# Pair sums of the compressed cache in the projection stage, and a triangular product from two rounded parts

### Which function is being tuned?

```
gather = lambda c: c[page_table].reshape((b, past) + c.shape[2:])
kc_all = jnp.concatenate([gather(c_ck), bi['kc']], axis=1)
vc_all = jnp.concatenate([gather(c_cv), bi['vc']], axis=1)
kcmp = rmsnorm(compress_blocks(kc_all, lp['nsa_pe_k'], lp['nsa_phi_k']), lp['nsa_kn_g'][0])
vcmp = compress_blocks(vc_all, lp['nsa_pe_v'], lp['nsa_phi_v'])
```

### What does the change do?

The row numbers for the compressed caches are computed in the projection stage. There GpSimd gathers each cache part in four pieces, two gathers ahead, adds them up between its copies for the first tiles, and writes the sums to DRAM; the second stage loads them. To make room, the last of the eight slices of the projection weight has a tensor of its own, which later holds the softplus parts. The softplus is rounded to F32R (high part), the remainder is a second F32R tensor (low part), and the triangular product is two F32R products in place of one F32 product. The softplus units have four PSUM banks in place of three, and ScalarE's last exponential of a unit comes one unit later.

```diff
-        arena = sb1("arena", [128, KD * NP1])
-        W1 = arena[:, :].rearrange("p (j n) -> p j n", j=KD)
+        arena = sb1("arena", [128, (KD - 1) * NP1])
+        tail = first_stages.enter_context(ExitStack())
+        W1_last = tail.enter_context(nc.sbuf_tensor("W1_last", [128, NP1], F32))
...
+        cmp_caches = [I[n][0].rearrange("n (s r) d -> (n s) (r d)", r=8) for n in ("cache_nsa_cmp_k", "cache_nsa_cmp_v")]
+        cmp_set = [TT[:, 0:4, 512:1024], OT[:, 4:8, 512:1024]]
...
             for c in range(NCH):
-                load(W1[:, :, c * CH:c * CH + CH], W1_d[:, :, c * CH:c * CH + CH], w_chunk_in[c])
+                load(W1_first[:, :, c * CH:c * CH + CH], W1_d[:, 0:KD - 1, c * CH:c * CH + CH], w_chunk_in[c])
+                load(W1_last[:, c * CH:c * CH + CH], W1_d[:, KD - 1, c * CH:c * CH + CH], w_chunk_in[c])
+            load(idx_c, RO_d, pt_in)
+            for s in range(4):
+                load(idx_pt[s:128:4, :], I["page_table"].rearrange("b j -> j b"), pt_in)
...
-            with pool.Fori(0, NT) as i:
+            G = nc.gpsimd
+
+            def cmp_gather(g):
+                if g >= 2:
+                    pool.wait_ge(cmp_half, 5 * (g - 1))
+                for q in range(4):
+                    G.indirect_dma_start(cmp_set[g % 2][:, q, :], None, cmp_caches[g % 2],
+                                         bass.IndirectOffsetOnAxis(ap=idx_cmp.bitcast(U32)[:, 4 * (g // 2) + q:4 * (g // 2) + q + 1], axis=0))\
+                     .then_inc(cmp_in[g % 2], 16)
+
+            def cmp_sum(g):
+                x = cmp_set[g % 2]
+                pool.wait_ge(cmp_in[g % 2], 64 * (g // 2 + 1))
+                at = 512 + 64 * (g % 8)
+                for n, (dst, a, b) in enumerate(((x[:, 0:2, :], x[:, 0:2, :], x[:, 2:4, :]), (x[:, 0, :], x[:, 0, :], x[:, 1, :]),
+                                                 (x[:, 0, 0:256], x[:, 0, 0:256], x[:, 0, 256:512]),
+                                                 (x[:, 0, 0:128], x[:, 0, 0:128], x[:, 0, 128:256]),
+                                                 (TT[:, 7 - g // 8, at:at + 64], x[:, 0, 0:64], x[:, 0, 64:128]))):
+                    G.tensor_tensor(dst, a, b, ALU.add).then_inc(cmp_half, 1)
+                    pool.wait_ge(cmp_half, 5 * g + n + 1)
+
+            pool.wait_ge(idx_ready, 1)
+            pool.wait_ge(kv_done, 2)
+            pool.wait_ge(xn_ready, 3)
+            cmp_gather(0)
+            cmp_gather(1)
+            for part in range(4):
+                if part:
+                    tile(part - 1)
+                for g in range(4 * part, 4 * part + 4):
+                    cmp_sum(g)
+                    if g + 2 < 2 * NB:
+                        cmp_gather(g + 2)
+            for a in range(2):
+                pool.dma_start(sums_d[:, a, :], TT[:, 7 - a, 512:1024]).then_inc(sums_out, 16)
+            pool.wait_ge(sums_out, 32)
+            with pool.Fori(3, NT) as i:
                 tile(i)
...
             mem_keys(1)
+            dve.wait_ge(pt_in, 80)
+            chain(V.tensor_scalar(idxf, idx_pt, 32.0, None, ALU.mult))
...
-        zbank = lambda u: bank((0, 1, 5)[u % 3])
+        zbank = lambda u: bank((0, 1, 4, 5)[u % 4])
...
-            sy.dma_start(idx_c, RO_d).then_inc(S2["pt_in"], 16)
-            for s in range(4):
-                sy.dma_start(idx_pt[s:128:4, :], I["page_table"].rearrange("b j -> j b")).then_inc(S2["pt_in"], 16)
-
+            sy.dma_start(small[:, SMALL - 1024:], sums_d.rearrange("p a x -> p (a x)")).then_inc(S2["sums_in"], 16)
...
-                    if x >= 3:
-                        pe.wait_ge(S2["a_ready"], x - 2)
+                    if x >= 4:
+                        pe.wait_ge(S2["a_ready"], x - 3)
...
-                    last = MM(zbank(v), K("negtri"), spu[v % 2], start=False, stop=True, skip_group_check=True)
+                    for part in (sp_hi, sp_lo):
+                        last = MM(zbank(v), negtri_r, part[v % 2], start=False, stop=(part is sp_lo), skip_group_check=True)
...
-                        act.wait_ge(S2["spA_ready"], u - 1)
+                        act.wait_ge(S2["R_ready"], u - 1)
...
-                v = u - 1
+                v = u - 2
                 if 0 <= v < len(units):
                     act.wait_ge(S2["tri_done"], v + 1)
...
-            dve.wait_ge(S2["pt_in"], 80)
-            chain(V.tensor_scalar(idxf, idx_pt, 32.0, None, ALU.mult))
...
+            V.tensor_copy(negtri_r, K("negtri")).then_inc(S2["tri_const"], 1)
...
+                    chain(V.scalar_tensor_tensor(zab[u % 2], zbank(u), 0.0, zab[u % 2], ALU.max, ALU.add))
                     if u >= 2:
                         dve.wait_ge(S2["tri_done"], u - 1)
-                    V.scalar_tensor_tensor(spu[u % 2], zbank(u), 0.0, zab[u % 2], ALU.max, ALU.add)\
-                        .then_inc(S2["spA_ready"], 1)
-                    dve.wait_ge(S2["spA_ready"], u + 1)
+                    chain(V.tensor_copy(sp_hi[u % 2], zab[u % 2]))
+                    V.tensor_tensor(sp_lo[u % 2], zab[u % 2], sp_hi[u % 2].bitcast(F32), ALU.subtract).then_inc(S2["spA_ready"], 1)
+                    if u >= 3:
+                        dve.wait_ge(S2["tri_done"], u - 1)
                     if kb == t:
-                        V.tensor_copy(Rsum[u % 3], spu[u % 2]).then_inc(S2["R_ready"], 1)
+                        V.tensor_copy(Rsum[u % 3], zab[u % 2]).then_inc(S2["R_ready"], 1)
                     else:
                         dve.wait_ge(S2["R_ready"], u)
-                        V.tensor_tensor(Rsum[u % 3], Rsum[(u - 1) % 3], spu[u % 2], ALU.add).then_inc(S2["R_ready"], 1)
+                        V.tensor_tensor(Rsum[u % 3], Rsum[(u - 1) % 3], zab[u % 2], ALU.add).then_inc(S2["R_ready"], 1)
...
```

More of the change, by code:

```diff
@@ L150, in row_offsets @@
     p = np.arange(128)[:, None]
-    return np.ascontiguousarray(np.concatenate([(p % 4) * 8 + np.arange(8)[None], p % 4], 1).astype(np.int32))
+    return np.ascontiguousarray(np.concatenate([(p % 4) * 8 + np.arange(8)[None], p % 4, (p % 4) * 4 + np.arange(4)[None]], 1).astype(np.int32))
 class Chain:
@@ L204, in build @@
         xm_d = nc.dram_tensor("normed_rows", [NCOL, D], F32).ap()
+        sums_d = nc.dram_tensor("block_sums", [128, 2, 512], F32).ap()
         slots_d = nc.dram_tensor("item_rows", [NITEM * IR, D], F32).ap()
@@ L232, in build @@
         idx_all = sb("page_rows", [128, 9 * NB], I32)
+        idx_cmp = sb("page_parts", [128, 4 * NB], I32)
         small = sb("small", [128, SMALL])
@@ L245, in build @@
         NGt = sb1("NGt", [128, NT, 12])
-        arena = sb1("arena", [128, KD * NP1])
-        W1 = arena[:, :].rearrange("p (j n) -> p j n", j=KD)
+        arena = sb1("arena", [128, (KD - 1) * NP1])
+        tail = first_stages.enter_context(ExitStack())
+        W1_last = tail.enter_context(nc.sbuf_tensor("W1_last", [128, NP1], F32))
+        W1_first = arena[:, :].rearrange("p (j n) -> p j n", j=KD - 1)
+        W1 = lambda j, at, w: W1_first[:, j, at:at + w] if j < KD - 1 else W1_last[:, at:at + w]
         wmem = TT[:, 0:4, :].rearrange("p a b -> p (a b)").rearrange("p (j n) -> p j n", j=KD)
@@ L326, in build @@
         first_in = [sem(f"first_in{n}") for n in range(3)]
+        pt_in, idx_ready, cmp_half, sums_out = (sem(n) for n in ("pages_in", "rows_ready", "sum_step", "sums_out"))
+        cmp_in = [sem(f"part_in{n}") for n in range(2)]
+        cmp_caches = [I[n][0].rearrange("n (s r) d -> (n s) (r d)", r=8) for n in ("cache_nsa_cmp_k", "cache_nsa_cmp_v")]
+        cmp_set = [TT[:, 0:4, 512:1024], OT[:, 4:8, 512:1024]]
+        idxf = OT[:, 7, 256:256 + NB]
+        idx_pt = OT[:, 7, 264:264 + NB].bitcast(I32)
+        idx_c = OT[:, 7, 272:272 + 13].bitcast(I32)
         w_chunk_in = [sem(f"w_chunk_in{n}") for n in range(5)]
@@ L648, in _ @@
             mem_keys(1)
+            dve.wait_ge(pt_in, 80)
+            chain(V.tensor_scalar(idxf, idx_pt, 32.0, None, ALU.mult))
+            for b in range(NB):
+                last = V.tensor_scalar(idx_all[:, 9 * b:9 * b + 8], idx_c[:, 0:8], idxf[:, b:b + 1], None, ALU.add)
+            chain(last)
+            chain(V.tensor_scalar(idxf, idx_pt, 4.0, None, ALU.mult))
+            for b in range(NB):
+                last = V.tensor_scalar(idx_all[:, 9 * b + 8:9 * b + 9], idx_c[:, 8:9], idxf[:, b:b + 1], None, ALU.add)
+            chain(last)
+            chain(V.tensor_scalar(idxf, idx_pt, 16.0, None, ALU.mult))
+            for b in range(NB):
+                last = V.tensor_scalar(idx_cmp[:, 4 * b:4 * b + 4], idx_c[:, 9:13], idxf[:, b:b + 1], None, ALU.add)
+            last.then_inc(idx_ready, 1)
             def normed(i, R):
@@ L824, in project @@
                     for j in range(4 * (h % 2), 4 * (h % 2) + 4):
-                        last = MM(bank(PBANK[c])[0:R, 0:CH], hTs[:, j, 0:R], W1[:, j, c * CH:(c + 1) * CH],
+                        last = MM(bank(PBANK[c])[0:R, 0:CH], hTs[:, j, 0:R], W1(j, c * CH, CH),
```

(29 more changed lines are left out.)

### What did one profiled run look like?

The page is one execution under the profiler, slowest core; times in us unless marked ns, Lnnn a source line. Parts: engine busy times, 40 slices in busy tenths (PEclk is TensorE's granted clock), DMA queues, the critical chain, the costliest instruction groups (busy, mean ns, idle before and its releaser), DMA issues. The chain is left out here.

```text
span 2108.6 us, 25522 instructions
## 1 busy us (share of the span) xinstructions
PE 1837.1 (87%) x9698; PEld 1166.5 (55%) x9698; DVE 840.8 (40%) x1440; ACT 540.4 (26%) x1153; POOL 479.0 (23%) x568
## 2 busy tenths in 40 slices
PE   5899999976998999684999999999999955899991
PEld 2345555543655778434897787787854422334440
DVE  1433333332254767483765656552211142111114
ACT  2123333222565555351221212121100000111110
POOL 0000000002054532110123323221100004565643
PEclk9999999986998999897999999999999977999996
DMA  8010001101021211574446656553421107777677
GB/s 310 31 53 27 27 28 34 38 13 37 26 81 61 82 61 39 211 269 139 134 147 216 197 188 202 169 192 106 148 88 60 60 12 314 285 269 249 226 253 260
DMA packets 145992, 281.49 MB, mean 133 GB/s; under 512 B 36375, under 2 KB 100544, under 8 KB 134313
## 3 DMA queue, kind: packets, MB, share of 16 engines
q0 software_dynamic: 49600, 181.54, 24.2%
q1 hardware_dynamic: 96298, 98.66, 14.8%
HBM read 341.03 MB, written 32.40 MB: 177 GB/s over the span
## 5 line engine op out<-in xcount | busy, mean ns | idle before, releaser
L825 PE MATMUL PS<-arena,OT 128*128 128x492 f32 x640 | 280.1, 585 | 7.5 <-ACT small L510 7.5
L2099 PE MATMUL PS<-rows_high,gate_high 128*128 128x344 f32 x768 | 262.1, 341 | 16.1 <-DVE rows_low L2221 16.1
L2101 PE MATMUL PS<-rows_high,gate_low 128*128 128x344 f32 x768 | 248.6, 324 | 0.0
L2100 PE MATMUL PS<-rows_low,gate_high 128*128 128x344 f32 x768 | 248.4, 323 | 0.0
L825 PEld LDWEIGHTS PS<-arena,OT 128*128 128x128 f32 x640 | 118.9, 192 | 133.0 <-issue 120.7
L2099 PEld LDWEIGHTS PS<-rows_high,gate_high 128*128 128x128 f32 x768 | 147.7, 192 | 45.8 <-issue 38.9
L2100 PEld LDWEIGHTS PS<-rows_low,gate_high 128*128 128x128 f32 x768 | 147.3, 192 | 2.0
L2101 PEld LDWEIGHTS PS<-rows_high,gate_low 128*128 128x128 f32 x768 | 147.2, 192 | 0.0
L2040 POOL DMA_INDIRECT TT<-in_cache_sb_k,page_rows x64 | 61.4, 960 | 318.8 <-DVE TT L2192 271.8
L2147 ACT ACTIVATE small<-PS 128x344 f32<-128x344 f32 x96 | 43.9, 457 | 347.8 <-PE PS L2105 347.7
L2105 PE MATMUL PS<-OT,small 128*128 128x344 f32 x384 | 126.5, 451 | 0.0
(11 more groups left out here) (531 smaller groups left out, 2998.7 us busy)
## 6 DMA issues: line engine op xcount, KB each, us to landing
gate<-in_w_in SPq DMA_DIRECT2D x32, 512.0 KB, 5.3
item_rows<-small SPq DMA_DIRECT2D x48, 256.0 KB, 5.5
arena<-in_w_in SPq DMA_DIRECT2D x5, 1968.0 KB, 19.1
OT<-in_x_prompt SPq DMA_DIRECT2D x8, 512.0 KB, 4.6
hT_scratch<-OT SPq DMA_DIRECT2D x8, 512.0 KB, 3.8
small<-in_w_branch SPq DMA_DIRECT2D x32, 128.0 KB, 6.7
arena_last<-in_x_prompt SPq DMA_DIRECT2D x8, 512.0 KB
normed_rows<-arena_last SPq DMA_DIRECT2D x8, 512.0 KB
```

What stands on the lines that cost most here:

```text
L825: last = MM(bank(PBANK[c])[0:R, 0:CH], hTs[:, j, 0:R], W1[:, j, c * CH:(c + 1) * CH], start=(j == 0), stop=(j == KD - 1))
L2099: MM(G, H[:, k, :], hTh[:, k, cols], start=(k == 0), stop=False)
L2100: MM(G, H[:, k, :], hTl[:, k, cols], start=False, stop=False)
L2101: MM(G, L[:, k, :], hTh[:, k, cols], start=False, stop=(k == KD - 1))
```

### What were the times without the change?

| what | value |
|---|---|
| time, median of 3 runs | 2120.8 us (2108.26 to 2122.67) |
| time of the profiled execution | 2110.71 us |
| its span | 2108.6 us |
| TensorE busy in the span | 1837.1 us (87%) |
| VectorE, ScalarE, GpSimd busy | 840.8, 540.4, 479.0 us |
| triangular products: first and last start | 519.7 and 668.7 us |
| softmax branches of the prompt | about 672 to 856 us |
| VectorE's wait for the page table at the start of stage two | 15.6 us, once |
| five additions of one gather on GpSimd (first four, last) | 5.05 + 0.32 us |
| issue of one gather on GpSimd | 0.96 us |

### What happened to the run time?

New time over old: 0.990, so faster.

The changed kernel took 2093.44 us in the median (2082.16 to 2102.14, four runs) beside 2121.74 us for the kernel before in the same comparison. The ratio is 0.990, with a 95% interval of 0.9865 to 0.9934: faster by about 21 us. The two medians lie 28.3 us apart; single executions of one kernel differ by 17 to 20 us. The profiled execution took 2094.12 us, its span is 2092.2 us, 16.4 us under the span before.

What follows compares the result with a forecast made beforehand. The prediction took TensorE to set the pace in the second stage's softplus part. Its terms, 14 + 6 + 1 - 2 = 19 us saved, gave 2101 us, 8 times in 10 between 2086 and 2114.

Steps and rivals of the forecast that it cites:

- Two F32R products save 0.4 us a unit, 14 us: Second stage, softplus units: the triangular product falls from 1.02 to 0.5 us, saving about 0.4 us per unit, 14 us over 36.
- VectorE, at 3.0 us a unit, should not take over, but only narrowly: Softplus units: with an added copy and subtraction VectorE needs 3.0 us per unit, just under the 3.2 us TensorE would need.
- The page table's wait at the stage's start, 6 us: Second stage's start: TensorE's 5.8 us wait for the first softplus rows goes, as the page-table wait moves to projection; 6 us.
- The sums leave the second stage: worth 1 us: Second stage: the pair sums lay beside a busy TensorE there, so moving them out saves perhaps 1 us.
- In the projection stage GpSimd's work fits, and VectorE's stretch costs 2 us: Projection stage: sums need about 44 us of GpSimd per 48 us tile, four tiles; adds stretching VectorE are charged 2 us.
- The strongest way to a slower kernel: Projection stage: VectorE's stretch falls wholly on the tiles' path, 23 us, kernel 2125 us; slower by over 1% got 0.07.

### Why was the prediction right, and why that is partly luck?

The main cause of the measured gain is the one that was forecast: the softplus units bound by TensorE. The triangular product as two F32R products shortens a full-clock unit from 3.37 to 2.96 us. With that product alone put back to F32 the kernel took 2110.84 us, a ratio to the kernel before of 0.9985 (0.9963 to 1.0007), against 0.990 (0.9865 to 0.9934) with it. All the other parts of the change together are therefore close to zero, and they are not small: the projection stage lost 22.1 us in the trace, and other terms gave about as much back.

- *Two F32R products save 0.4 us a unit, 14 us.* Right in size: 0.41 us; 11.8 us over the units in the traces, at granted clocks of 0.91 and 0.93; 15 us against two other traces in which the units of the change ran at 0.93 too (127.6 and 127.7 us). But the product itself, priced to fall from 1.02 to 0.5 us, fell from 0.86 to 0.65 us up to the carried sum, half of the saving. The other half lies between the logits and the product (0.97 to 0.78 us), which no term covered; why it is there the runs don't show.
- *VectorE, at 3.0 us a unit, should not take over, but only narrowly.* The conclusion was right, the margin wider: its four operations take 0.69 + 0.43 + 0.69 + 0.69 = 2.5 us, in a unit of 2.96 us. The 0.95 us that the sum used had itself been stretched by GpSimd's additions, which the change takes away from there.
- *The page table's wait at the stage's start, 6 us.* Right: 16.9 us to the first triangular product became 10.6 us.
- *The fourth PSUM bank and ScalarE's exponential one unit later* were not priced at all. With the product put back to F32 the units took 142.7 us, 149.0 us before, so 6.3 us come from these two and from the additions that left the units. The waits that end were to be seen before the change, as 7.0 us of idle TensorE over the units: 4.8 us in 22 waits of a logits product for ScalarE's exponential, which these two parts concern, and one wait of 1.9 us for GpSimd, busy with additions.
- *The sums leave the second stage: worth 1 us.* With additions put back beside the softmax branches these took 179.7 us against 175.5, and TensorE was idle for 11.1 us of them against 8.5; before the change it was idle for 13.1 us. So the term was too small: some 3 to 5 us. The other 7 to 9 of the 12 us that the traces show for the branches go with a clock of 0.94 before and 0.99 after, which also varied, 0.95 to 0.99, between kernels alike in that stretch; that part is not shown to be the change's.
- *In the projection stage GpSimd's work fits, and VectorE's stretch costs 2 us.* This is the step that failed. It does fit: GpSimd's copies never came late, it waited for ScalarE ahead of each. But the stage ended 22.1 us later (16.7 and 18.8 us in two other executions of the same work). With the wide additions left out and every gather kept, the tiles stood at 47.6 to 48.1 us and the stage ended 24.2 us earlier; with the additions kept and the gathers left out it still ended 12.7 us later than before the change. So gathers without wide additions cost nothing, and additions cost 12.7 us by themselves; the other 9.4 us show only with both, where the additions are spread over more of the tile. VectorE is only 35% busy in the projection stage, and the prediction took 2 us for it; but operations there lie in a chain between TensorE's products, and an addition of 2.36 us can be laid in full upon an operation of 0.28 us. In a tile of the change TensorE waited 1.6 and 1.5 us for operations of VectorE for which it did not wait before. TensorE pays beyond the waits as well. In the stretch up to the first copy and in the two tiles after it its granted clock was 0.86, 0.94 and 0.97, with the additions left out 0.94, 1.00 and 1.00. With the gathers left out the first of these stretches came 8.0 us late at a clock of 0.83 although the wait for VectorE's sample rows was 2.7 us, as before the change (5.2 us in the change). From 60 us on, that stretch had 0.83 to 0.90 in the four traces with additions, 0.94 and 0.95 in the two without; how the additions would bring the lower clock there is open.
- *The strongest way to a slower kernel* priced just this stretch, at 23 us, and the stage did lose 16.7 to 22.1 us. Its working did not come out as said: VectorE's busy time rose by 31 us over the stretch up to the first copy and the three tiles after it, only part of that reached TensorE, and part of the loss goes with the clock. Its total of 2125 us does not follow from the other terms; with 23 us in place of the 2 us they give about 2123 us. The kernel is faster all the same because that rival held everything else at the forecast, while the units' other waits and the relief of the branches gave some 8 to 10 us that were in neither sum, and the branches' clock some 7 us more in the traces.

The predicted 2101 us lay 8 us from the median: an error of 15 to 20 us in one term was met by gains that had no term or too small a one. The direction and the main cause were forecast; that the number came so close is luck.

### What carries over to other kernels?

An engine's idle share says little of what another engine's work beside it costs it: VectorE was 35% busy, and GpSimd's additions still cost the stage 16.7 to 22.1 us. Look for short operations between two TensorE products, and count one wide GpSimd addition (2.36 us here) for each that may be caught, not a fraction of the busy time. Work moved out of a stage takes its interference with it: durations read beside it are too long for the kernel after (0.95 us, then 0.69), and the stage it enters pays. When several things change in one loop, read each wait in it that the change can end, also the small ones: 22 waits of about 0.2 us for ScalarE made 4.8 us.

### What did the runs show of the hardware?

- GpSimd's additions held up VectorE's multiplications between SBUF operands, the widest for the rest of the addition: a 128x256 multiplication 2.44 us in place of 0.28, a 32x128 one 1.29 in place of 0.28 in the mean. A multiplication with an operand in PSUM (0.69 us for 128x512) and the reciprocal (1.75 us) kept their times beside them. Gathers issued by GpSimd, at 38% of the DMA engines, left the tile at 48.0 us.
- At a granted clock of 1.00 and with the same shape, two F32R products of 128x512 occupy TensorE for 0.65 us up to the next product, one F32 product for 0.86 us.
- The granted clock of the same work differs between executions: over the softmax branches 0.95 to 0.99 in four kernels that are alike there, 175.5 to 180.4 us. A difference of 5 us in one stage between two single traces is within that.
